# Half-slot weight pairs for three down projections, a new order in the first of them, and a changed opening

## The diff under test

The units of a down projection now lie in pairs, two successive units in the two halves of one slot (`slot`, `half`, `behind`). Four of them, in place of three, are rounded and split in the up projection, two behind the third-last hidden tile, two behind the second-last and none behind the last (`units_turned`); in the down projection the splits are put ahead of each chunk's addition by a table (`READY_BEFORE`), and ScalarE's table load moves behind the first of them. In the first down projection alone, TensorE takes the first two thirds of chunks 0 and 1, and then the last thirds of both (`DOWN_ORDER`). In the opening, SyncE issues all four transfers of x; ScalarE rounds unit 2 ahead of the second half of the squares, VectorE splits it ahead of the root, x is copied ahead of the index keys, and TensorE spreads the root between the halves of unit 2. In the second block's branch products, one split moves behind the gating.

```diff
--- before.py
+++ after.py
@@ -86,24 +86,65 @@
     return SLOT
 
 
+def down_index(u):
+
+    return u - U[UNIT_NAME[u]] if UNIT_NAME[u].startswith("DN") else None
+
+
+def slot(u):
+
+    j = down_index(u)
+    return u % RING if j is None else (u - j + j // 2) % RING
+
+
 def half(u):
-
-    return (u - U[UNIT_NAME[u]]) // 3 % 2 if UNIT_NAME[u].startswith("DN") else 0
+    return 0 if down_index(u) is None else down_index(u) % 2
 
 
 def behind(u):
 
-    return 2 * RING if UNIT_NAME[u].startswith("DN") and u >= U[UNIT_NAME[u]] + 3 else RING
-
-
-
-LOADS = [sum(v % RING == u % RING and half(v) == half(u) for v in range(u)) for u in range(N_UNITS)]
-
-
-
-
-POOL_LOWS = {0: 5, 2: 3, 4: 5}
-LATE_BEFORE = {0: 0, 2: 3, 4: 8}
+    j = down_index(u)
+    if j is not None:
+        return 3 + j - j // 2 if j < 2 * RING else 2 * RING
+    for m in range(RING):
+        if u > m and UNIT_NAME[u - m - 1].startswith("DN"):
+            return 5 - m
+    return RING
+
+
+
+
+DOWN_ORDER = {"DN1": [(0, 0), (0, 1), (1, 0), (1, 1), (0, 2), (1, 2)] + [(c, r) for c in range(2, 8) for r in range(3)]}
+for _name in ("DN2", "DN3"):
+    DOWN_ORDER[_name] = [(c, r) for c in range(8) for r in range(3)]
+
+
+def chunk_done(name, c):
+
+    return DOWN_ORDER[name].index((c, 2)) + 1
+
+
+
+READY_BEFORE = {"DN1": (9, 10, 12, 15, 18, 21, 24, 26), "DN2": (6, 9, 12, 15, 18, 21, 24, 26), "DN3": (6, 9, 12, 15, 18, 21, 24, 24)}
+
+
+def units_turned(name, r, n_hidden):
+
+
+    u = U[name] + n_hidden
+    if not isinstance(r, int) or r < n_hidden - 3:
+        return (U[name] + r + 3,)
+    return ((u, u + 1), (u + 2, u + 3), ())[r - n_hidden + 3]
+
+
+
+LOADS = [sum(slot(v) == slot(u) and half(v) == half(u) for v in range(u)) for u in range(N_UNITS)]
+
+
+
+
+POOL_LOWS = {0: 2, 2: 3, 4: 5}
+LATE_BEFORE = {0: 0, 2: 6, 4: 11}
 LO, _at = {}, 0
 for _name, _n in [("N0", POOL_LOWS[0]), ("Y0", 2), ("Y1", 2), ("MRG1", 4), ("H1", H1), ("P", 1),
                   ("N2", POOL_LOWS[2]), ("H2", H2), ("N4", POOL_LOWS[4]), ("MRG2", 4), ("H3", H2)]:
@@ -342,7 +383,7 @@
 
         def place(tile, u):
             c = half(u) * SLOT // 2
-            return tile[:, u % RING, c:c + width(u)]
+            return tile[:, slot(u), c:c + width(u)]
 
         def early_part(tile, b):
 
@@ -396,7 +437,8 @@
         def _(sp):
             xin = A["x"][0].rearrange("(i p) d -> p i d", p=P)
             for h in range(2):
-                sp.dma_start(xtok[:, 0, h * 512:(h + 1) * 512], xin[:, 0, h * 512:(h + 1) * 512]).then_inc(x_loaded[h], 16)
+                for i in range(2):
+                    sp.dma_start(xtok[:, i, h * 512:(h + 1) * 512], xin[:, i, h * 512:(h + 1) * 512]).then_inc(x_loaded[h], 16)
 
             def view(name):
                 return A[name][0].rearrange("(k p) n -> p k n", p=P)
@@ -405,9 +447,9 @@
 
                 if u >= RING:
                     sp.wait_ge(rest, u - behind(u) + 1 + 3 * i3)
-                transfers = pieces(raw[:, u % RING, half(u) * SLOT // 2:])
+                transfers = pieces(raw[:, slot(u), half(u) * SLOT // 2:])
                 for dst, src in transfers:
-                    sp.dma_start(dst, src).then_inc(loaded[half(u)][u % RING], LOADED // len(transfers))
+                    sp.dma_start(dst, src).then_inc(loaded[half(u)][slot(u)], LOADED // len(transfers))
 
             def load_early(name, c0):
                 for b, signal, value in ((0, early_loaded, 16), (1, loaded[0][1], LOADED)):
@@ -512,14 +554,11 @@
             def load_down(name, w, parts):
 
                 wv = A[w][0].rearrange("(k p) n -> p k n", p=P)
-                for c in range(K):
-                    k0 = 0
-                    for r, nk in enumerate(parts):
-                        def pieces(slot, k0=k0, nk=nk):
-                            return [(slot[:, 0:nk * P].rearrange("p (k n) -> p k n", k=nk),
-                                     wv[:, k0:k0 + nk, c * P:(c + 1) * P])]
-                        load(U[name] + 3 * c + r, pieces)
-                        k0 += nk
+                for j, (c, r) in enumerate(DOWN_ORDER[name]):
+                    def pieces(slot, k0=sum(parts[:r]), nk=parts[r]):
+                        return [(slot[:, 0:nk * P].rearrange("p (k n) -> p k n", k=nk),
+                                 wv[:, k0:k0 + nk, c * P:(c + 1) * P])]
+                    load(U[name] + j, pieces)
 
             load_up("UP1", "w_up", H1)
             load_down("DN1", "w_down", (8, 8, 8))
@@ -585,7 +624,7 @@
         def _(act):
             def round_unit(u, i3=0):
 
-                act.wait_ge(loaded[half(u)][u % RING], LOADED * (LOADS[u] + 1) + LOADED * i3)
+                act.wait_ge(loaded[half(u)][slot(u)], LOADED * (LOADS[u] + 1) + LOADED * i3)
                 if u >= RING:
                     act.wait_ge(mm_done, group(u - behind(u) + 1) + 3 * i3)
                 act.activation(place(wh, u), place(raw, u), ACT.Copy).then_inc(rounded, 1)
@@ -640,9 +679,6 @@
                                    scale=param("mix_norm", k)).then_inc(ux_high, 1)
 
             act.dma_start(prow[0:8, 0, :], A["mix_norm"].rearrange("l (r p) -> (l r) p", p=P)).then_inc(gain_loaded, 16)
-            xin = A["x"][0].rearrange("(i p) d -> p i d", p=P)
-            for h in range(2):
-                act.dma_start(xtok[:, 1, h * 512:(h + 1) * 512], xin[:, 1, h * 512:(h + 1) * 512]).then_inc(x_loaded[h], 16)
             act.wait_ge(consts, CONSTS)
             preload(ACT.Sqrt)
             act.wait_ge(gain_turned, 1)
@@ -656,12 +692,12 @@
             act.wait_ge(loaded[0][1], LOADED)
             act.activation(early_part(wh, 1), early_part(raw, 1), ACT.Copy).then_inc(rounded, 1)
             square_tokens(0)
+            round_unit(2)
             square_tokens(1)
             act.wait_ge(stat_done, 1)
             act.activation(rms[:, :], msq[:, 0, :], ACT.Sqrt, bias=eps[:, :], scale=1.0 / D).then_inc(root_done, 1)
-            round_unit(2)
+            round_unit(3)
             copy_inv(0)
-            round_unit(3)
             act.wait_ge(read_d, 1)
             act.dma_start(kidx[64:128, :], kidx[0:64, :]).then_inc(ki_twice, 16)
             round_unit(4)
@@ -984,7 +1020,8 @@
                     copy_low(r, i)
                     if r or not isinstance(i, int):
                         activate(r - 1, i)
-                    round_unit(U[name] + r + 3, i)
+                    for u in units_turned(name, r, n_hidden):
+                        round_unit(u, i)
                     if conv_too:
                         first_tap_of(r, i)
 
@@ -1001,25 +1038,23 @@
 
             def ffn_down(name, n):
 
-                preload(ACT.Sqrt)
-
                 def square(c):
-                    xc, slot = x[:, c:c + 1, :], 0 if c == 0 else 3 if c == 7 else 2 - c % 2
+                    xc, at = x[:, c:c + 1, :], 0 if c == 0 else 3 if c == 7 else 2 - c % 2
                     if 1 <= c < 7:
                         act.wait_ge(added, ADDED[n] + c - 2)
                     act.wait_ge(read_d, READ_BY["D"][group(U[name]) + 3 * c + 3])
                     if n in UNSCALED:
                         act.activation(xh[:, c:c + 1, :], xc, ACT.Copy, scale=param(NORMS[n], c)).then_inc(ux_high, 1)
-                    act.activation(squares[:, slot:slot + 1, :], xc, ACT.Square).then_inc(sq_done, 1)
-
-                for r in range(3):
-                    round_unit(U[name] + 3 + r)
+                    act.activation(squares[:, at:at + 1, :], xc, ACT.Square).then_inc(sq_done, 1)
+
+                begun = 4
                 for c in range(8):
+                    for u in range(U[name] + begun, min(U[name] + READY_BEFORE[name][c], N_UNITS)):
+                        round_unit(u)
+                    begun = READY_BEFORE[name][c]
+                    if c == 0:
+                        preload(ACT.Sqrt)
                     square(c)
-                    units = range(U[name] + 3 * c + 6, U[name] + 3 * c + 9) if c < 6 else range(U[name] + 24, U[name] + 26) if c < 7 else ()
-                    for u in units:
-                        if u < N_UNITS:
-                            round_unit(u)
 
             ffn_up("UP1", ACT.Gelu_apprx_tanh, H1, 1)
             ffn_down("DN1", 2)
@@ -1327,16 +1362,16 @@
             for b, ready, value, signal in ((0, early_round, 1, early_half), (1, rounded, 2, rest)):
                 dve.wait_ge(ready, value)
                 dve.tensor_tensor(early_part(wl, b), early_part(raw, b), early_part(wh, b).bitcast(F32), ALU.subtract).then_inc(signal, 1)
+            rest_unit(2)
             dve.wait_ge(sq_done, 2)
             dve.tensor_tensor(msq[:, 0, :], msq[:, 0, :], msq[:, 1, :], ALU.add).then_inc(stat_done, 1)
             norm_inverse(0)
-            rest_unit(2)
+            for e in range(4):
+                copy_x(e)
             dve.wait_ge(mm_done, 1)
             dve.wait_ge(inv_copied, 1)
             dve.tensor_tensor(kidx[0:64, :], bank(0)[0:64, 0:T], root[0:64, :], ALU.mult)
```

(77 more changed lines are left out.)

## What the kernel has to compute

```python
# first block: hidden width 3072, causal convolution of width 3 on the gate
up = xn @ w_up[l]
g_ffn = _causal_dwconv(up[..., :D_FF], ffn_conv_w[l], ffn_conv_b[l])
x = x + (jax.nn.gelu(g_ffn) * up[..., D_FF:]) @ w_down[l]
...
# second block, twice: hidden width 2816
def swiglu_ffn(x, w_in, w_out):
    gate, up = jnp.split(x @ w_in, 2, axis=-1)
    return (jax.nn.silu(gate) * up) @ w_out
...
x = x + 0.5 * swiglu_ffn(rms_norm(x, ffn1_norm[li]), ffn1_w_in[li], ffn1_w_out[li])
...
x = x + 0.5 * swiglu_ffn(rms_norm(x, ffn2_norm[li]), ffn2_w_in[li], ffn2_w_out[li])
```

```python
xn = _rmsnorm(x, mix_norm[l])
h = xn @ w_in[l]
```

## Baseline

| what | value |
|---|---|
| time, median of 3 runs | 1052.11 us (1051.79 to 1053.94) |
| profiled execution's own time | 1051.96 us |
| its span | 1050.2 us |
| TensorE busy | 1037.2 us (99%) |
| VectorE busy | 776.7 us (74%) |
| ScalarE busy | 588.9 us (56%) |
| DMA, mean over the span | 178 GB/s |
| TensorE idle, largest: line 2391, waiting for GpSimd's low parts (first down projection) | 2.6 us, 2 times |
| TensorE busy and granted clock, 610 to 660 us (second down projection) | 50.00 of 50.00 us, 1.00 |
| TensorE busy and granted clock, 980 to 1030 us (third down projection) | 50.00 of 50.00 us, 1.00 |
| spacing of VectorE's splits on the chain of waits in the first up projection | 5.7 us (298.77, 304.49, 310.20, ...) |

### One profiled run, no edit

How to read it: one execution, slowest core, us unless ns; L and a number is a source line. 1 busy time by engine, 2 the same in 40 slices (tenths; PEclk the granted TensorE clock), 3 DMA queues, 4 the chain that set the end, 5 groups by cost and what they waited for, 6 DMA issues and landing times.

```text
span 1050.2 us, 18083 instructions
## 1 busy us (share of the span) xinstructions
PE 1037.2 (99%) x6894; PEld 948.7 (90%) x6894; DVE 776.7 (74%) x962; ACT 588.9 (56%) x831; POOL 183.8 (18%) x209
## 2 busy tenths in 40 slices
PE   8999999999999999999999999999999999999998
PEld 7899999899888887899888888999989998888887
DVE  5799875768999996558887866575686688878653
ACT  5665799445656555457545444446576455454442
POOL 0400001222311211012222221010000222222210
PEclk9999999999999999999999999999999999999999
DMA  7745366755766666466776576664434557765761
GB/s 232 243 148 159 121 203 198 241 161 162 198 172 188 187 178 196 120 204 195 204 199 185 140 215 181 201 200 160 160 122 161 161 161 201 197 180 143 218 183 41
DMA packets 289762, 186.94 MB, mean 178 GB/s; under 512 B 6719, under 2 KB 286342, under 8 KB 289702
## 3 DMA queue, kind: packets, MB, share of 16 engines
q1 hardware_dynamic: 289006, 184.97, 59.9%
q10 hardware_dynamic: 696, 1.14, 0.3%
HBM read 184.94 MB, written 1.08 MB: 177 GB/s over the span
## 4 chain that ended last, share of the span: by engine, by line
PE 83%; DVE 10%; ACT 3%; issue 3%; DVEq 0%; DMA 0%; ACTq 0%; POOL 0%; POOLq 0%
PE psum L1886 19%; PE psum L1922 18%; PE psum L2391 10%; PE psum L1891 10%; PE psum L2394 5%; DVE wl L1260 5%; PE psum L2443 3%; PE psum L1861 2%; PE psum L1863 2%; PE psum L1862 2%; DVE logit L1693 2%; PE psum L2446 1%; DVE page_x L1664 1%; ACT logit L979 1%; DVE page_x L1676 1%
## 5 line engine op out<-in xcount | busy, mean ns | idle before, releaser
L1260 DVE TENSOR_TENSOR wl<-raw,wh 128x2048 fp32r<-128x2048 f32 (+3 forms) x210 | 414.0, 1988 | 95.1 <-ACT wh L591 94.8
L591 ACT ACTIVATE wh<-raw 128x2048 fp32r<-128x2048 f32 (+3 forms) x211 | 329.9, 1582 | 26.2 <-PE psum L1863 11.9
L1886 PE MATMUL psum<-parts,wh 128*128 128x512 f32 x1226 | 294.1, 391 | 0.0
L1886 PEld LDWEIGHTS psum<-parts,wh 128*128 128x128 f32 x1226 | 224.9, 188 | 43.8 <-DVE wl L1260 0.5
L1922 PE MATMUL psum<-parts,wh 128*128 128x256 f32 x1120 | 203.3, 285 | 1.9 <-issue 1.1
L1922 PEld LDWEIGHTS psum<-parts,wh 128*128 128x128 f32 x1120 | 173.9, 192 | 3.6 <-issue 2.1
L1891 PEld LDWEIGHTS psum<-parts,wl 128*128 128x128 f32 x1226 | 158.0, 191 | 6.5
L1891 PE MATMUL psum<-parts,wl 128*128 128x256 f32 x1226 | 160.0, 283 | 0.0
L1922 PE MATMUL psum<-parts,wl 128*128 128x256 f32 x560 | 156.0, 283 | 0.0
L2391 PE MATMUL psum<-parts,wh 128*128 128x512 f32 x476 | 121.0, 394 | 2.6 <-POOL parts L1200 2.6
L957 ACT ACTIVATE page_q<-psum 128x512 f32<-128x512 f32 x68 | 40.4, 594 | 125.2 <-PE psum L1891 125.0
(11 more groups left out here) (267 smaller groups left out, 1223.5 us busy)
## 6 DMA issues: line engine op xcount, KB each, us to landing
raw<-in_ffn_w_in SPq DMA_DIRECT2D x88, 512.0 KB
raw<-in_w_up SPq DMA_DIRECT2D x48, 512.0 KB
raw<-in_w_in SPq DMA_DIRECT2D x23, 1024.0 KB
raw<-in_w_mix_in SPq DMA_DIRECT2D x20, 1024.0 KB
raw<-in_ffn_w_out SPq DMA_DIRECT2D x32, 448.0 KB
raw<-in_w_down SPq DMA_DIRECT2D x24, 512.0 KB
raw<-in_ffn_w_out SPq DMA_DIRECT2D x16, 512.0 KB
raw<-in_w_attn_br SPq DMA_DIRECT2D x4, 1024.0 KB
```

The source lines that it names most:

```text
L591: act.activation(place(wh, u), place(raw, u), ACT.Copy).then_inc(rounded, 1)
L1260: dve.tensor_tensor(place(wl, u), place(raw, u), place(wh, u).bitcast(F32), ALU.subtract).then_inc(rest, 1)
L1886: mm(banks[base + s], wh[:, u % RING, w:w + P], both[:, t0 + k, :, :].rearrange("p h t -> p (h t)"), start=(k == 0), stop=False)
```

## Measured

New time over old: 0.9935, so faster.

The changed kernel takes 1045.38 us (median of 4 runs, 1045.19 to 1045.61) against 1051.95 us before (4 runs, 1050.87 to 1053.94). The ratio is 0.9935, with a 95% interval of 0.9923 to 0.9947: 0.65% faster, or about 6.6 us. The prediction was 1046.7 us, a gain of 5.4 us. The span of the profiled execution went from 1050.2 to 1043.7 us.

A forecast was written before the change was run, and what follows sets the result against it. The prediction took the whole kernel to be bound by TensorE, busy 1037.2 us of a 1050.2 us span. It summed 1052.1 - 4.7 (first down projection) - 0.7 (kernel start) = 1046.7 us, range 1045.2 to 1049.3.

The forecast's parts named there:

- the new order of the first down projection: Start of the first down projection: the last third starts at about 398.05, after the awaited low parts, gaining 4.7 us.
- the doubled half units on VectorE: Up projection: two half units replace one whole without delaying the last hidden tiles; the opposite case gave 1054.5 us, slower 0.03.
- The share of the clock in the old gap: First down projection: waits of 2.6 us cost more, as the granted clock was 0.80, then 0.89, from 392.47 to 399.45.
- the claim that the change touches only two places where TensorE waits: Whole kernel: gains only at the first down projection's start, 4.7 us, and the kernel's start, 0.7 us.
- The opening: Kernel start: removes a 0.79 us wait, starts TensorE about 0.2 us sooner; 0.7 of 1.0 us counted, weights' transfers being later.
- The second and third down projections: These two later projections run at clock 1.00 without gaps, so they give nothing.

## Afterwards

### Why the prediction was right about the down projection, and wrong about where else time would come from

**The main cause is the new order of the first down projection, and it was foreseen.** Before, TensorE reached the last third of the first chunk ahead of the low parts of the last two hidden tiles; it waited 1.36 and 1.26 us, and the granted clock then stood at 0.80. Taking the second chunk's first two thirds in between fills that time with products. With only the plain order put back, the changed kernel went from 1045.38 to 1050.07 us, and its waits came back as 1.56 and 1.27 us with a clock of 0.84. From the traces the order is worth 4.28 us, the largest part of the 6.5 that the span lost.

**That term was put at 4.7 us and measured 3.97.** The kernel before has these starts of thirds in its first down projection:

```profile
386.89 2.00 PE L2391 MATMUL psum<-parts,wh 128*128 128x512 f32 x8
...
399.45 2.34 PE L2391 MATMUL psum<-parts,wh 128*128 128x512 f32 x8
...
402.57 2.00 PE L2391 MATMUL psum<-parts,wh 128*128 128x512 f32 x8
```

The loss before was 4.51 us when it is taken at these starts (386.89 to 402.57, less four undisturbed thirds of 2.793). The prediction had the first chunk end at 399.65, and it ended by 399.45, so 0.2 us was too much from the start. The other 0.53 us is still lost after the change. The prediction counted nothing for weights that come late in the new order, but the first of the two last thirds could not begin until its weights were split, at 396.26 in place of 395.82, and its products then took 2.11 us in place of 2.00. The forecast that the doubled half units on VectorE would not hold up the last hidden tiles was nearly right: in the changed kernel with the plain order put back, the loss is 4.81 us in place of 4.51, so they cost about 0.3 us at most.

**The share of the clock in the old gap was read too simply.** The prediction had the waits cost more than their 2.6 us because the clock was low behind them. The sum of 4.51 us does not depend on that reading, but the share of the clock does. In the kernel before with idle products filling the gap, the clock stayed at 1.00 and the eight small products took 1.12 us in place of 1.91, but only 0.67 us was won there, and 0.40 us came back as a wait for the next split. So the low clock by itself cost about 0.7 us there, less than its slow products suggest. The Trainium skill, TensorE: Matmul & The Clock Gate, section "What's actually happening", says that the throttled state is the default and that activity releases it. The traces agree: 0.80 behind the gap, 1.00 with the gap filled.

**The step that failed is the claim that the change touches only two places where TensorE waits.** The prediction counted gains at the start of the first down projection and at the third unit of the opening alone. The list of waits of the kernel before names two more places, 1.1 us put down to "issue" behind the first norm and 0.5 us for VectorE's low parts in the branch products, and the change reaches both. The prediction passed over two small edits, of which the first stands in the diff (`POOL_LOWS`) and not in the description of the change:

- GpSimd makes two of the first norm's eight low parts in place of five, VectorE six in place of three. This stretch gained 1.07 us. With the old shares alone put back, TensorE waited 1.46 us for GpSimd and the kernel took 1046.72 us in place of 1045.38. In that execution a transfer of weights also landed about 1.4 us later; beside another execution with the new shares and as late a landing, TensorE went on 1.29 us later.
- In the second block's branch products one split moved behind the gating. This stretch gained 0.79 us. With the split alone put back, a wait of 0.49 us returned and the kernel took 1046.13 us in place of 1045.38.

Together these are 1.86 us for which the prediction counted nothing. They outweigh what the down projection fell short of. That the forecast came within 1.3 us is partly luck: 1.86 us passed over and 0.47 too little for the opening stand against 0.73 too much for the first down projection and 0.50 that the other two lost.

**The opening was put at 0.7 us and gave 1.17.** The wait of 0.79 us for the third unit is gone, as foreseen. TensorE's transposes of x start at 5.20 us in place of 6.24, 1.04 sooner, where 0.2 had been counted. The rounding of the first weights then waits for its own transfer, which is issued later, and 0.41 us is left of the 1.04. So the later transfers of weights did cost, 0.63 us, for which the prediction had taken off 0.3; the earlier start had been sized too small by more. How much of the 1.17 lasts depends on GpSimd's share: with the old shares put back, TensorE's product behind the first norm starts at 43.33 in place of 44.08, which leaves 0.75 us of it. Which part of the opening's edits gives which share was read from the traces only; none was undone by itself.

**The second and third down projections were put at nothing and lost 0.26 and 0.24 us.** The changed kernel's timelines of VectorE, GpSimd and TensorE at the second one:

```profile
610.27 2.28 DVE L1295 TENSOR_TENSOR wl<-raw,wh 128x896 fp32r<-128x896 f32 x2
...
611.68 1.47 POOL L1235 TENSOR_TENSOR parts<-page_g,parts 128x256 fp32r<-128x256 f32 x1
...
613.20 0.19 PEld L2420 LDWEIGHTS psum<-parts,wh 128*128 128x128 f32 x1 [0.41 <-POOL parts L1235]
```

The kernel before has GpSimd's same operation 5.08 us behind the projection's start (612.64) in place of 5.25 (606.43), and shorter:

```profile
617.72 0.74 POOL L1200 TENSOR_TENSOR parts<-page_g,parts 128x256 fp32r<-128x256 f32 x1
```

Two splits now run on VectorE while GpSimd makes the last hidden tile's low part; that takes 1.47 us in place of 0.74, and the next weights wait 0.41 us. The third down projection shows the same, with 1.47 us in place of 0.73 and a wait of 0.40 us. This cause is read from the traces and was not tested by a run.

**Why GpSimd's end depends on VectorE.** A low part of this size takes GpSimd 0.74 us when nothing holds it. With five tiles, three took 0.72 to 0.74 us, and the first and the fourth took 3.85 and 2.77; with two tiles, both were held and took 4.85 and 3.02. Each held tile ended about 0.6 us after VectorE's last instruction with two SBUF inputs (SBUF is the memory on the chip that holds the tiles): with five tiles at 37.43 and 41.56, where VectorE's low parts ended at 36.82 and its split at 40.97, and with two tiles at 37.01 and 40.00, where they ended at 36.42 and 39.40. With five tiles one more, of 0.72 us, follows the split. The split itself took 2.87 us there, with a tile of GpSimd begun just ahead of it, and 2.27 with two tiles. The Trainium skill, SBUF — State Buffer, section "SBUF: two separate sides", says that VectorE's operations with two SBUF inputs and GpSimd's reads exclude each other for a whole instruction, and that the loser blocks. The traces agree: VectorE's splits, norm products and low parts have two SBUF inputs, and beside them GpSimd's tiles take several times 0.74 us. Which of the two goes first is not seen from the starts: in the changed kernel GpSimd's second tile is shown from 36.98 and the split from 37.13, and the tile is the one that is held.

### What to carry to other kernels

When a matrix product waits for the last pieces of its input, let it start a second output chunk on the pieces that are there, and come back for the rest of both; here that turned 4.5 us of wait and lower clock into 0.5. Go through the list of waits and ask of each one whether any line of the diff touches its chain, constants included: two waits of 1.1 and 0.5 us, passed over, were worth 1.9 us. Don't take the slow products behind a wait as so much time to be won; with the clock kept up, part of it came back as a wait for the next weights.

### What the runs showed of the hardware that was not expected

- GpSimd got no turn in a run of VectorE's instructions with two SBUF inputs: beside the norm products and low parts of the first norm, one tile took 4.85 us in the changed kernel and ended 0.59 us after the last of them, where the same operation takes 0.74 us when nothing holds it.
- Between the shown end of GpSimd's last low part and TensorE's first product lay 1.08 us in the kernel before (43.00 to 44.08) and 1.09 us with the old shares put back (42.24 to 43.33), which the profile calls "issue". In the down projection the same kind of release took 0.05 us (GpSimd's end at 395.33, TensorE's start at 395.38). With two tiles and a late landing of the weights the product followed GpSimd's end by 0.40 us (41.64 to 42.04), without a wait. What the 1.08 us consists of stays open.
